# Layer norms between weight-streaming phases: one more chunk summed on GpSimd, a separate signal for the mean, and the next weight split moved

## What was changed

GpSimd adds up seven of the eight chunks and of their squares, before six. The mean has a signal of its own ("mean"), and ScalarE's square of the mean and the centring of the first two chunks wait for it alone; the variance waits for "means". Two more chunks are centred behind the variance, the other four within the loop as before. At the norms that are not folded, ScalarE's split of the second weight unit stands between the squares of the last two chunks, and VectorE's stands behind the loop over the chunks. The load of the function table for Ln and Exp stands in the last unit of the phase before.

```diff
 def sums_pool(pool, s, T, source, mean):
-    for cc in range(KC - 2):
+    for cc in range(KC - 1):
...
 def means_pe(pe, s, T, source):
...
+    def mean_of(bank_, summed, x, ready):
+        pe.matmul(banks[:, bank_, 0:T], c("mean1024"), summed, start=True, stop=False)
+        pe.wait_ge(*ready)
+        return pe.matmul(banks[:, bank_, 0:T], c("mean1024"), x, start=False, stop=True)
     if source is not None:
-        means(4, [(POOL_.at("sum", s, KC - 3), sums[:, 0, 0:T])] + [(source(cc), h[:, cc, 0:T]) for cc in last])
-    means(5, [(POOL_.at("sq sum", s, KC - 3), sums[:, 1, 0:T])]
-          + [(ACT_.at("sq", s, cc), squares[:, cc % 2, 0:T]) for cc in last]).then_inc(*PE_.up(("means", s)))
+        pe.wait_ge(*POOL_.at("sum", s, KC - 2))
+        mean_of(4, sums[:, 0, 0:T], h[:, KC - 1, 0:T], source(KC - 1)).then_inc(*PE_.up(("mean", s)))
+    pe.wait_ge(*POOL_.at("sq sum", s, KC - 2))
+    mean_of(5, sums[:, 1, 0:T], squares[:, (KC - 1) % 2, 0:T], ACT_.at("sq", s, KC - 1))\
+        .then_inc(*PE_.up(("means", s)))

 def rstd_act(act, s, T, mean):
-    if s in TAKES and s != 7:
+    if s in FOLDED and s != 7:
         split_hi(act, TAKES[s].u0 + 1, early=True)
-    act.preload_act_table_set("natural_log_exp_and_others")
-    act.wait_ge(*PE_.at("means", s))
     if mean:
+        act.wait_ge(*PE_.at("mean", s))
         act.activation(var[:, 0:T], banks[:, 4, 0:T], ACT.Square).then_inc(*ACT_.up(("mean2", s)))
...
     else:
+        act.wait_ge(*PE_.at("means", s))
...
+CENTRED_FIRST, CENTRED_EARLY = 2, 4
 def centre_dve(dve, s, T):
     dve.wait_ge(*ACT_.at("mean2", s))
+    for cc in range(CENTRED_FIRST):
+        centre_chunk(dve, s, T, cc)
+    dve.wait_ge(*PE_.at("means", s))
     dve.tensor_tensor(var[:, 0:T], banks[:, 5, 0:T], var[:, 0:T], ALU.subtract).then_inc(*DVE_.up())
     dve.wait_ge(*DVE_.here())
     dve.tensor_scalar(var[:, 0:T], var[:, 0:T], 0.0, None, ALU.max).then_inc(*DVE_.up(("var", s)))
-    for cc in range(KC // 2):
+    for cc in range(CENTRED_FIRST, CENTRED_EARLY):
         centre_chunk(dve, s, T, cc)

 def norm1_dve(dve, s, T):            # the same move in last_norm1_dve and norm2_dve
-    if s in TAKES:
-        split_lo(dve, TAKES[s].u0 + 1, early=True)
     centre_dve(dve, s, T)
...
+    if s in TAKES:
+        split_lo(dve, TAKES[s].u0 + 1, early=True)

 def last_norm1_act(act, s):
-    split_hi(act, TAKES[s + 1].u0 + 1, early=True)
     rstd_act(act, s, S, True)

 def out_act(act, name, s=None, T=None):
...
-        if s is not None:
+        if s is None:
+            continue
+        if i < ph.n - 1:
             squares_act(act, s, T, last_evicted(ph), (2 * i, 2 * i + 1))
+            continue
+        act.preload_act_table_set("natural_log_exp_and_others")
+        squares_act(act, s, T, last_evicted(ph), (KC - 2,))
+        if s not in FOLDED:
+            split_hi(act, (TAKES[s] if s in TAKES else TAKES[s + 1]).u0 + 1, early=True)
+        squares_act(act, s, T, last_evicted(ph), (KC - 1,))
```

More of the change, by code:

```diff
@@ L634, in means_pe @@
     def means_pe(pe, s, T, source):
[L637 to L642, removed]
-        if source is not None:
-            means(4, [(POOL_.at("sum", s, KC - 3), sums[:, 0, 0:T])] + [(source(cc), h[:, cc, 0:T]) for cc in last])
-        means(5, [(POOL_.at("sq sum", s, KC - 3), sums[:, 1, 0:T])]
-              + [(ACT_.at("sq", s, cc), squares[:, cc % 2, 0:T]) for cc in last]).then_inc(*PE_.up(("means", s)))
+        def mean_of(bank_, summed, x, ready):
+            pe.matmul(banks[:, bank_, 0:T], c("mean1024"), summed, start=True, stop=False)
+            pe.wait_ge(*ready)
+            return pe.matmul(banks[:, bank_, 0:T], c("mean1024"), x, start=False, stop=True)
+        if source is not None:
+            pe.wait_ge(*POOL_.at("sum", s, KC - 2))
[3 more added lines that the diff above has]
+            .then_inc(*PE_.up(("means", s)))
     TAKES = {s: ph for s, ph in zip([x for x in range(6)] + list(range(7, 13)), after_norm)}
     def rstd_act(act, s, T, mean):
-        if s in TAKES and s != 7:
+        if s in FOLDED and s != 7:
             split_hi(act, TAKES[s].u0 + 1, early=True)
-        act.preload_act_table_set("natural_log_exp_and_others")
-        act.wait_ge(*PE_.at("means", s))
         if mean:
+            act.wait_ge(*PE_.at("mean", s))
             act.activation(var[:, 0:T], banks[:, 4, 0:T], ACT.Square).then_inc(*ACT_.up(("mean2", s)))
@@ L754, in norm1_dve @@
                     .then_inc(*DVE_.up(("n", s, cc)))
-            if cc < KC // 2:
-                centre_chunk(dve, s, T, cc + KC // 2)
+            if cc < KC - CENTRED_EARLY:
+                centre_chunk(dve, s, T, cc + CENTRED_EARLY)
             if cc and s < 6:
                 low_dve(dve, s, T, cc - 1, uhi, ulo)
+        if s in TAKES:
+            split_lo(dve, TAKES[s].u0 + 1, early=True)
     def norm1_act(act, s, T):
@@ L787, in last_norm1_dve @@
         at = VEC2[name][0]
-        split_lo(dve, TAKES[s + 1].u0 + 1, early=True)
         gain = v2[:, l, at:at + KC]
@@ L799, in last_norm1_dve @@
                     .then_inc(*DVE_.up(("n", s, cc)))
-            if cc < KC // 2:
-                centre_chunk(dve, s, S, cc + KC // 2)
+            if cc < KC - CENTRED_EARLY:
+                centre_chunk(dve, s, S, cc + CENTRED_EARLY)
             if cc:
@@ L808, in last_norm1_dve @@
                 folded_lo_dve(dve, s + 1, k)
+        split_lo(dve, TAKES[s + 1].u0 + 1, early=True)
     def last_norm1_act(act, s):
-        split_hi(act, TAKES[s + 1].u0 + 1, early=True)
         rstd_act(act, s, S, True)
```

## The computation

```python
def layer_norm(x, g, b):
    mu = jnp.mean(x, axis=-1, keepdims=True)
    var = jnp.mean(jnp.square(x - mu), axis=-1, keepdims=True)
    return (x - mu) * lax.rsqrt(var + LN_EPS) * g + b

def first_block(...):            # per layer: ffn, attention, ffn
    h = layer_norm(ALPHA * h + 0.5 * gate * swiglu(modulate(h, shift, scale), w_in, w_out), g, b)
    ...
    h = layer_norm(ALPHA * h + gate * attention(u, w_qkv, w_o), g, b)
    ...

def second_block(...):           # per layer: ffn, mixer, ffn
    x = x + 0.5 * _swiglu(_rms_norm(x, ffn1_norm[l]), ffn1_wi[l], ffn1_wo[l])
    u = _rms_norm(x, mix_norm[l])
    ...
    x = x + merged @ w_out[l]
    x = x + 0.5 * _swiglu(_rms_norm(x, ffn2_norm[l]), ffn2_wi[l], ffn2_wo[l])
```

## The kernel as it stood

| what | value |
|---|---|
| time, median of 3 runs | 2806.98 us (2803.12 to 2812.2) |
| profiled execution: its time, its span | 2812.04 us, 2809.8 us |
| TensorE matmuls busy | 2654.3 us, 94% |
| VectorE, ScalarE, GpSimd busy | 1653.5, 1107.3, 337.3 us |
| mean granted clock of TensorE | 0.968 of full speed |
| TensorE (line 423) waited for a chunk's low half (line 708) | 42.6 us in 10 waits, the longest 7.4 us |

### One profiled run, no edit

One profiled execution on the slowest core, in us unless ns is written; L12 is line 12 of the kernel. 1 busy time (PEld: TensorE's weight loads), 2 busy tenths in 40 slices (PEclk: granted clock), 3 DMA queues, 4 the chain that ended last, 5 costly groups with the idle time before them and its releaser, 6 DMA issues.

```text
span 2809.8 us, 41284 instructions
## 1 busy us (share of the span) xinstructions
PE 2654.3 (94%) x16160; PEld 2283.3 (81%) x16160; DVE 1653.5 (59%) x2556; ACT 1107.3 (39%) x1545; POOL 337.3 (12%) x407
## 2 busy tenths in 40 slices
PE   6999998989899998999998889989899999998999
PEld 3888876956688886888887489989889999997989
DVE  4653737686574564665744855555565566564555
ACT  3222224265421224222224653444554444454443
POOL 3000022032300004100021020010001100000210
PEclk9999999999999999999999999999999999997999
DMA  6442524521253351453533035545324454431544
GB/s 251 168 156 94 194 86 150 188 75 53 91 198 108 134 172 60 158 193 120 185 108 112 1 113 189 187 140 186 125 94 141 165 197 165 167 127 54 189 162 152
DMA packets 64239, 394.19 MB, mean 140 GB/s; under 512 B 7425, under 2 KB 8929, under 8 KB 29025
## 3 DMA queue, kind: packets, MB, share of 16 engines
q1 hardware_dynamic: 41072, 308.78, 31.1%
q0 software_dynamic: 21328, 77.34, 8.1%
q10 hardware_dynamic: 1696, 6.08, 0.6%
HBM read 391.13 MB, written 1.05 MB: 140 GB/s over the span
## 4 chain that ended last, share of the span: by engine, by line
PE 82%; DVE 10%; ACT 4%; issue 2%; DMA 1%; POOL 1%; ACTq 0%; POOLq 0%; DVEq 0%
PE banks L408 24%; PE banks L410 23%; PE banks L409 23%; DVE wlo L373 3%; ACT whi L365 2%; PE banks L433 1%; PE banks L434 1%; PE banks L435 1%; DMA shift_start<-in_w_mod 1%; PE banks L423 1%; PE banks L1047 1%; PE banks L424 1%; PE banks L425 1%; DVE banks L1122 1%; PE banks L1060 1%
## 5 line engine op out<-in xcount | busy, mean ns | idle before, releaser
L373 DVE TENSOR_TENSOR wlo<-raw,whi 128x2048 fp32r<-128x2048 f32 (+1 forms) x272 | 668.1, 2456 | 460.5 <-ACT whi L365 460.4
L365 ACT CAST whi<-raw 128x2048 fp32r<-128x2048 f32 (+1 forms) x272 | 548.2, 2016 | 251.1 <-PE banks L410 212.2
L408 PE MATMUL banks<-uhi,whi 128*128 128x512 f32 (+1 forms) x1648 | 602.2, 365 | 2.9 <-DVE wlo L373 2.9
L410 PE MATMUL banks<-uhi,wlo 128*128 128x512 f32 (+1 forms) x1648 | 601.1, 365 | 0.0
L409 PE MATMUL banks<-ulo,whi 128*128 128x512 f32 (+1 forms) x1648 | 601.0, 365 | 0.0
L408 PE MATMUL banks<-u2hi,whi 128*128 128x256 f32 x1312 | 375.3, 286 | 6.0 <-DVE wlo L373 3.5
L409 PE MATMUL banks<-u2lo,whi 128*128 128x256 f32 x1312 | 371.5, 283 | 0.0
L410 PE MATMUL banks<-u2hi,wlo 128*128 128x256 f32 x1312 | 371.1, 283 | 0.0
L408 PEld LDWEIGHTS banks<-uhi,whi 128*128 128x128 f32 x1648 | 310.3, 188 | 58.8 <-DVE wlo L373 3.3
L409 PEld LDWEIGHTS banks<-ulo,whi 128*128 128x128 f32 x1648 | 310.3, 188 | 54.6
L410 PEld LDWEIGHTS banks<-uhi,wlo 128*128 128x128 f32 x1648 | 310.2, 188 | 54.7
(11 more groups left out here) (380 smaller groups left out, 4038.4 us busy)
## 6 DMA issues: line engine op xcount, KB each, us to landing
raw<-in_ffn_in SPq DMA_DIRECT2D x132, 1024.0 KB, 4.8
raw<-in_ffn_out SPq DMA_DIRECT2D x48, 1408.0 KB, 6.2
mod_slot<-in_w_mod POOLq DMA_DIRECT2D x128, 512.0 KB, 3.5
raw<-in_w_merge SPq DMA_DIRECT2D x32, 1024.0 KB, 4.8
raw<-in_w_in SPq DMA_DIRECT2D x26, 1024.0 KB, 4.7
raw<-in_na_qkv SPq DMA_DIRECT2D x12, 1024.0 KB, 4.7
raw<-in_w_out SPq DMA_DIRECT2D x8, 1024.0 KB, 4.7
raw<-in_wa_qkv SPq DMA_DIRECT2D x6, 1024.0 KB, 4.8
```

Of the source, the lines that this page charges most:

```text
L365: act.copy(whi[u % 2][:, 0:unit_size[u]], raw[u % 2][:, 0:unit_size[u]]).then_inc(hi_done, 1)
L373: dve.tensor_tensor(wlo[u % 2][:, 0:n], raw[u % 2][:, 0:n], whi[u % 2][:, 0:n].bitcast(F32), ALU.subtract).then_inc(lo_done, 1)
L408: pe.matmul(out, w_hi, x_hi[:, k, 0:T], start=(n == 0), stop=False)
L410: mm = pe.matmul(out, w_lo, x_hi[:, k, 0:T], start=False, stop=(n == len(chunks) - 1))
```

## Measured

The edit cost 0.52% of the run time.

The change makes the kernel slower. The first timing gave 2825.52 us against 2809.17 us, four executions each: a ratio of 1.0052 (95% interval 1.0031 to 1.0072). A second one, twelve executions against 23, gave 2817.13 us against 2807.74 us: 1.0030 (1.0015 to 1.0045). The forecast was 2804 us with 2811 us as its upper bound. One execution of an experiment's kernel, at 6559.85 us, stands apart from all others, and its ratio leaves it out. Twenty-nine executions of the kernel before, on one chip, ranged from 2797.79 to 2818.84 us, so single executions tell little here; the traces tell where the time lies.

A forecast was written before the change was run, and what follows sets the result against it. TensorE was taken to wait at the norms on the chain to the first normalised chunk; about 4 us won at wide norms, 1 at narrow, up to 2 lost to rope: about 3 less of 2807, so 2804 us, range 2796 to 2811.

The forecast's parts named there:

- what bounds a norm: At the norms: TensorE idles from the last product to the first normalised chunk, then the next phase's first unit runs.
- the gain at norm 1: Norm 1: first multiplication by rstd about 1.1 us earlier, mostly from two chunks centred ahead; variance about 0.2 us earlier.
- about 4 us won at four wide norms: At the four norms of 512 columns: the earlier start forecast at norm 1, about 1.1 us, holds at each.
- 2.29 us just fit: nothing is lost: Behind the last chunk of wide norms: VectorE's 2.29 us weight split ends as the second unit starts, costing nothing.
- the rope tables: First norm ahead of the mixer: rope work stands behind VectorE's split, so a unit already waited for comes up to 2 us later.
- The narrow norms: At the three narrow norms: the late split takes back most of the earlier start, leaving plus 1 us together.
- the folded norms: At the folded norms: no change.
- strongest way to slower: At all eight norms: split ends after the first unit, TensorE stalls some 2 us each, 2820 us; chance of slower 0.09.

## Review

### Why the prediction was wrong

**The main cause.** The change is slower because VectorE's split of the second weight unit now stands behind the last chunk. That part alone, in the kernel before, made it slower by a ratio of 1.0024 (1.0010 to 1.0038), and TensorE's matmuls fell behind by 9.9 us at the twelve norms of its trace. The whole change lost 8.5 us there; the changed kernel with the split back at its old place lost none (-1.3 us), and took 2813.69 us, 1.0012 (0.9995 to 1.0029). The seventh sum on GpSimd took away what should have paid for the late split: with six sums again, and the late split kept, the wide norms gained 6.9 us and the kernel was level, 1.0006 (0.9990 to 1.0021). With the split early, the seventh sum makes no difference that the timing shows: 1.0012 with it, 1.0006 without.

**Right: what bounds a norm, and the gain at norm 1.** The forecast had the first multiplication by rstd about 1.1 us earlier, mostly by the two chunks centred ahead of the variance. At norm 1 it came 0.9 us earlier, all of it by those two chunks: the variance itself, forecast 0.2 us earlier, began at the same point of the norm.

**Wrong: about 4 us won at four wide norms.** This step took norm 1 for all, and counted GpSimd's wait at full clock. At norms 2 to 4 the mean's matmuls stood still 2.3 us until GpSimd had added the seventh chunk, and the granted clock fell behind that (0.68 on average from 716.3 to 721.6 us). So the first units started 0.7 us later than before, not 1.1 us earlier; at norm 1, with the same wait but at full clock, it was 0.9 us earlier. With six sums there was no such idle time, and all four started 1.4 us earlier. The gain was real, and the seventh sum ate it.

**Wrong in part: "2.29 us just fit: nothing is lost".** The forecast set the end of the split against the second unit's start at norm 1 and took that for all four wide norms. With the split behind the last chunk, the second unit started 13.6 us behind the first unit's start at each of norms 1 to 3. In the kernel before it was 13.65 and 13.64 us at norms 1 and 3, where the split did just fit, but 13.14 at norm 2, which lost 0.4 us. Behind norm 4 the units have 256 columns and TensorE is sooner done: 11.95 us before, 13.34 after, 1.4 us lost, and as much at norm 5. The waits that the profile shows (0.5 us at norms 1 to 3, 1.2 at norm 4) are not the loss: at norm 1 the first unit ran at a higher granted clock than before (0.87 against 0.81 up to the second unit), and took 12.63 us instead of 13.41.

**Missed: the split and GpSimd get in each other's way.** Behind norm 1 GpSimd scales the residual, eight chunks, while VectorE splits. That took 8.59 us in the changed kernel and 6.46 before; the modulation weights that GpSimd then fetches were issued at 448.87 us, before at 447.14, VectorE's work on them came later, and with it the split of the third unit. TensorE waited 4.60 us for it, before 2.88; this is the largest loss at norm 1. With the late split alone in the kernel before, the scaling took 8.61 us and the wait was 4.48; with the split early in the changed kernel, 6.48 and 2.06. The rows of the changed kernel, then of the kernel before:

```profile
440.34 8.59 POOL L737 TENSOR_SCALAR h<-h,gA,bA 128x512 f32<-128x512 f32 x8
...
440.74 6.46 POOL L732 TENSOR_SCALAR h<-h,gA,bA 128x512 f32<-128x512 f32 x8
...
458.63 0.50 PE L408 MATMUL banks<-uhi,whi 128*128 128x512 f32 x1 [2.88 <-DVE wlo L373]
```

Behind norm 6 GpSimd sums the squares of norm 7 in the same moment. From the timeline of the changed kernel:

```profile
1871.91 4.33 POOL L631 TENSOR_TENSOR sums<-sums,squares 128x256 f32<-128x256 f32 x3
...
1871.96 2.82 DVE L373 TENSOR_TENSOR wlo<-raw,whi 128x2048 fp32r<-128x2048 f32 x1
...
1879.19 1.22 PE L637 MATMUL banks<-sums,k 128*128 128x256 f32 x2 [6.12 <-POOL sums L631]
```

and of the one with the split early:

```profile
1866.37 2.46 POOL L631 TENSOR_TENSOR sums<-sums,squares 128x256 f32<-128x256 f32 x3
```

Three sums took 4.33 us beside the split and 2.46 us without it, and the split itself 2.82 us, not 2.28. TensorE's wait for them was 6.12 us (3.10 before, 4.25 with seven sums and the split early), and the 1.6 us that norm 6 had won at its start were lost. The Trainium skill (SBUF — State Buffer, "SBUF: two separate sides") says that VectorE and GpSimd share one pair of ports under an exclusive lock, which a VectorE operation with two SBUF inputs takes against a GpSimd operation that reads SBUF; by that rule one has to wait for the whole of the other, and these rows agree with it, in both directions.

**Right: the rope tables, though not the price of the norm.** The forecast had the unit behind the first norm ahead of a mixer come up to 2 us later, since the rope tables' work stands behind the split. TensorE waited 6.8 us for it, before 4.9, and 6.7 with the late split alone in the kernel before. With the unit behind it norm 8 lost 2.6 us. The narrow norms, forecast to win 1 us, won nothing: norms 5 and 6 lost 0.6 us together. That the folded norms 9, 10 and 12 don't change is neither shown nor refuted: together they moved by -0.25 us in one trace of the changed kernel and by +1.5 us in the other, nearly all of it at norm 9.

**The other side.** The forecast's strongest way to slower was a split that ends after the first unit. It did end after the first unit at norms 1 to 5, for waits of 0.5 to 1.2 us, not 2, and only norms 2, 4 and 5 lost time by it. The larger part of the loss came through GpSimd and the work behind the split (2.3 us at norm 1, 2.2 at norm 6, 2.8 at norm 8), for which the sum had no term but the rope's.

### What to carry to other kernels

When work is moved off the head of a stage to its tail, look up who waits for it at the tail, who else runs there, and what stands behind it on the same engine: a deadline that "just fits" at one norm is missed at the next, where the unit is shorter. A sum handed to GpSimd pays only while its operands come early; for a chunk that arrives with the last product, TensorE's own accumulation was shorter, 0.86 us for a 128x512 matmul against 1.3 us of GpSimd, and it kept TensorE busy. Undo parts singly and together: here each of two parts, put back alone, brought back nearly the whole loss, since the early split hides in the wait that the seventh sum makes.

### What the runs showed of the hardware

Behind an idle time of 2.3 us, within a few matmuls, TensorE's granted clock fell to its lower level at norms 2 to 4 of the changed kernel and not at norm 1 (0.68 on average over 5.3 us at norm 2); with the split early it fell at norms 2 and 3 and not at norms 1 and 4. What decides between them was not tried. At the wide norms TensorE starts the first unit at the lower clock (0.69 on average from 430 to 436 us at norm 1), and how soon it gets the higher one varies: the first unit took 12.62 us at norm 2 of the changed kernel and 13.45 us there with six sums, where the granted clock was 0.50 from 724 to 730 us, the unit's first five. The earlier fall is not shown to be the reason, since norm 1 had none and took 12.63 us. VectorE and GpSimd got in each other's way: three GpSimd sums took 4.33 us instead of 2.46 and VectorE's split 2.82 instead of 2.28, and eight GpSimd scalings took 8.59 us instead of 6.46 with the split at its usual 2.28. And the sections outside the norms differ between executions of one kernel: the second trace of the changed kernel lost 6.6 us against the first in the first mixer and won 11.4 us in the second. Over some 240 us of the first the granted clock was 0.94 in one trace and 0.92 in the other, over the second 0.91 and 0.96. Why it settles one way or the other stays open.
